# Attention's probabilities as TensorE's stationary operand, with V and a ones column streamed: queries on the partitions, outputs turned by matmuls with the identity

**Profiler page.** How to read it: one execution, slowest core, us unless ns; L and a number is a source line. 1 busy time by engine, 2 the same in 40 slices (tenths; PEclk the granted TensorE clock), 3 DMA queues, 4 the chain that set the end, 5 groups by cost and what they waited for, 6 DMA issues and landing times.

```text
span 3231.7 us, 50579 instructions; the slowest of 8 cores (3211.0 to 3231.7 us)
## 1 busy us (share of the span) xinstructions
PE 3021.4 (93%) x17216; PEld 1292.8 (40%) x17216; DVE 1412.5 (44%) x2191; ACT 1738.3 (54%) x2267; POOL 159.6 (5%) x282
## 2 busy tenths in 40 slices
PE   2988999999998999999999899999999889999998
PEld 0333344444443344444443234444444333344443
DVE  0655354442365544443155544444316554444422
ACT  2687882431377886243048788424206878823321
POOL 0001000000000100000000000000000000000000
PEclk9999999999998999999999899999999989999999
DMA  8452263434362325434436235343435422334332
GB/s 173 108 84 48 59 107 71 86 66 79 72 139 53 69 67 85 85 68 77 79 88 114 46 74 96 62 90 66 77 68 113 87 50 66 58 68 80 72 71 76
DMA packets 77203, 258.38 MB, mean 80 GB/s; under 512 B 17568, under 2 KB 27424, under 8 KB 58016
## 3 DMA queue, kind: packets, MB, share of 16 engines
q0 software_dynamic: 47968, 207.18, 37.5%
q1 hardware_dynamic: 28992, 47.97, 4.1%
HBM read 420.33 MB, written 41.94 MB: 143 GB/s over the span
## 4 chain that ended last, share of the span: by engine, by line
PE 83%; DVE 5%; issue 4%; ACT 4%; DMA 1%; SPq 1%; ACTq 0%; DVEq 0%
PE psall L840 14%; PE psall L827 13%; PE psall L689 11%; PE psall L777 10%; PE psall L648 7%; PE psall L747 6%; PE psall L787 5%; PE psall L811 3%; PE psall L695 3%; PE psall L583 3%; PE psall L643 2%; PE psall L758 2%; PE psall L536 1%; SPq L1522 1%; DMA xT_s<-xT 1%
## 5 line engine op out<-in xcount | busy, mean ns | idle before, releaser
L957 ACT ACTIVATE pring<-psall,sm_s 128x1024 bf16<-128x1024 f32 x480 | 529.1, 1115 | 84.0 <-PE psall L648 81.5
L689 PE MATMUL psall<-pring,arena 128*128 128x256 bf16 (+1 forms) x2560 | 518.8, 319 | 12.9 <-DVE raw L1203 7.3
L827 PE MATMUL psall<-hT_s,wring 128*128 128x512 bf16 x2048 | 464.1, 389 | 14.4 <-ACT hT_s L892 14.2
L840 PE MATMUL psall<-arena,wring 128*128 128x512 bf16 x2048 | 452.5, 379 | 0.0
L954 ACT ACTIVATE pring<-psall 128x1024 bf16<-128x1024 f32 x384 | 389.4, 1025 | 84.4 <-PE psall L648 82.4
L777 PE MATMUL psall<-hT_s,wring 128*128 128x512 bf16 x1536 | 362.8, 379 | 6.8 <-ACT rf L1045 6.8
L875 ACT ACTIVATE sqb<-xT_s 128x512 bf16<-128x512 f32 x144 | 90.0, 628 | 499.2 <-DVE xT_s L1371 443.8
L648 PE MATMUL psall<-arena 64*128 64x256 bf16 (+1 forms) x2560 | 344.0, 320 | 5.1 <-ACT pring L954 3.8
L1045 ACT ACTIVATE rf<-psall,sm_s 128x512 f32<-128x512 f32 x192 | 131.9, 689 | 348.6 <-PE psall L777 348.6
L827 PEld LDWEIGHTS psall<-hT_s,wring 128*128 128x128 bf16 x2048 | 204.4, 100 | 272.3 <-issue 60.0
L689 PEld LDWEIGHTS psall<-pring,arena 128*128 128x128 bf16 x2560 | 226.9, 99 | 212.3 <-issue 94.2
(11 more groups left out here) (122 smaller groups left out, 2769.0 us busy)
## 6 DMA issues: line engine op xcount, KB each, us to landing
wring<-w_ff POOLq DMA_DIRECT2D x64, 1024.0 KB, 8.2
wring<-w_mod POOLq DMA_DIRECT2D x48, 1024.0 KB, 12.6
wring<-w_gb POOLq DMA_DIRECT2D x48, 768.0 KB, 7.1
wring<-w_qkv POOLq DMA_DIRECT2D x28, 1024.0 KB, 8.7
nv<-stage SPq DMA_DIRECT2D x72, 256.0 KB, 2.2
nkT<-stage SPq DMA_DIRECT2D x72, 256.0 KB, 2.3
wring<-w_o POOLq DMA_DIRECT2D x8, 1024.0 KB, 8.5
nf<-rbx POOLq DMA_DIRECT2D x16, 448.0 KB, 6.7
```

Of the source, the lines that this page charges most:

```text
L689: mm = pe.matmul(ps[:, 4 + x, q0:q0 + n], v, pring[:, i % NP, x, o:o + n], start=st.first, stop=stop)
L827: mm = pe.matmul(bank(("F", l, j, h)), wv[:, k, j % 4 * 128:(j % 4 + 1) * 128], hT[:, k, h * 512:(h + 1) * 512], start=k == 0, stop=k == 7)
L840: mm = pe.matmul(bank(("E", l, c, h)), wv[:, j, :], arena[:, j * 1024 + h * 512:j * 1024 + (h + 1) * 512], start=j == 0, stop=j == 31)
L957: act.activation(out=pring[:, i % NP, :, :], in_=ps[:, 2 * (i % 2):2 * (i % 2) + 2, :], func=AF.Exp, bias=smc("mb", st.col), scale=0.125). ...
```

**Starting point.**

- median of 3 runs: 3220.71 us (3218.04 to 3223.17)
- profiled execution, time / span of its slowest core: 3232.76 / 3231.7 us
- PE / ACT / DVE busy, whole span: 3021.4 (93%) / 1738.3 (54%) / 1412.5 (44%) us
- chain that ended last: PE 83%, DVE 5%, issue 4%, ACT 4%
- second layer's attention, 936 to 1280 us: PE / ACT / DVE busy: 318.8 / 278.0 / 172.0 us, granted clock 0.97
- a stretch of its mix A, 980 to 1080 us: PE / ACT / DVE busy: 83.6 / 76.3 / 52.5 us, granted clock 0.90
- exponential of a step, without and with a bias column (L954, L957): 1025 and 1115 ns
- ACT on denominators, 936 to 1280 us (L973, L975, L976, L982): 38.8 us
- ACT on the full-width norms of A's outputs there (L1004, L1016): 10.6 us
- a load of 128x128 weights in the records (L536, L689; PEld): 96 to 98 ns

**Computes.**

```python
def blocked_attention(q, k, v):          # GQA (mix B), and both maps of mix A
    s = jnp.einsum('bqhgd,bkhd->bhgqk', qblk, k) * scale
    p = jax.nn.softmax(s, axis=-1).astype(v.dtype)
    return jnp.einsum('bhgqk,bkhe->bqhge', p, v)

def diff_attention(q, k, v, lam, lam_init, g_subln):       # mix A: V is 128 wide
    o1 = blocked_attention(q[:, :, :HA, None], k[:, :, :HA], v)[:, :, :, 0]
    o2 = blocked_attention(q[:, :, HA:, None], k[:, :, HA:], v)[:, :, :, 0]
    o = o1 - lam * o2
    return rmsnorm(o, g_subln) * (1.0 - lam_init)

# mix C, neighbourhood attention: V is 64 wide
p = softmax(concat([q k^T * scale + bias, q k_ctx^T * scale]))
o = p_lat @ v_lat + p_ctx @ v_ctx

y = gates[0] * (oa @ w_ba) + gates[1] * (ob @ w_bb) + gates[2] * (oc @ w_bc)
```

**Modification.** In the values of every mix, the probabilities of 128 queries become the weights and V, with one column of ones behind each head, streams: 129 columns in A, 65 in B and C, so that the outputs come with queries on the partitions and the denominators in a column of their own. VectorE takes reciprocals of these columns and multiplies them in; in A it also forms the difference, whose norm is now taken per query along the free axis. Four matmuls with the identity per unit ("T") turn the outputs back to features on the partitions, and VectorE copies them out. The fill plan is laid anew, with pieces of two matmuls instead of three and modulation blocks in two halves in four spare columns of bank 4; the squares of B's projections go from ScalarE to VectorE.

```diff
+    quarters = ((0, 2), (2, 4), (4, 6), (6, 8))
     for i, t in enumerate(V_LATE):
         plan[i].append(Fill("V", ("A", t), 0, 8, 5 - i))
-    for i, name in enumerate([("B", "k", 0, 0), ("B", "k", 0, 1)] + [("B", "q", j, h) for j in range(2) for h in range(2)]):
-        n = 2 + 12 * i
-        for m, (k0, k1) in enumerate(thirds):
+    tiles = [("B", "k", 0, 0), ("B", "k", 0, 1)] + [("B", "q", j, h) for j in range(4) for h in range(2)]
+    for i, name in enumerate(tiles):
+        n = 2 + 10 * i
+        for m, (k0, k1) in enumerate(quarters):
             plan[n + m].append(Fill("P", name, k0, k1, 7))
-        plan[n + 4].append(Fill("R", name, 0, 0, 7))
-        plan[n + 6].append(Fill("Q", name, 0, 0, 7))
-        plan[n + 9].append(Fill("M", mods.pop(0), 0, 0, 7))
-    n = NA + LAG
-    vs = [("V", ("C", t)) for t in range(8)]
-    for i, name in enumerate([("B", "q", j, h) for j in (2, 3) for h in range(2)]):
-        kind, other = vs.pop(0)
-        for m, (k0, k1) in enumerate(thirds):
-            plan[n + m].append(Fill("P", name, k0, k1, 7))
-            plan[n + 3 + m].append(Fill(kind, other, k0, k1, 6))
-        plan[n + 4].append(Fill("R", name, 0, 0, 7))
-        plan[n + 5].append(Fill("Q", name, 0, 0, 7))
+        plan[n + 5].append(Fill("R", name, 0, 0, 7))
+        plan[n + 7].append(Fill("Q", name, 0, 0, 7))
+        if 1 <= i < 9:
+            mod = mods.pop(0)
+            plan[n + 6].append(Fill("M", mod, 0, 2, 4))
+            plan[n + 8].append(Fill("M", mod, 2, 4, 4))
+    for g in range(8):
+        plan[DONE_AT[("A", g)] + 9].append(Fill("T", ("A", g), 0, 0, 7))
+    cs = [("V", ("C", t)) for t in range(8)] + [("P", ("C", d, j, h)) for j in range(4) for d in "kq" for h in range(2)]
+    n = NA + LAG + 1
+    for i, (kind, name) in enumerate(cs):
+        for m, (k0, k1) in enumerate(quarters):
+            plan[n + m].append(Fill(kind, name, k0, k1, 6 if i < 3 else (7, 6)[i % 2]))
+        n += 5 if i < 3 else 4
+        if i == 2:
+            n = 1 + 10 * len(tiles)
+    end = n
+    for mix in "BC":
+        for g in range(8):
+            at = DONE_AT[(mix, g)] + 3
+            while at < end and not (plan[at] and plan[at][0].kind in "PV" and plan[at][0].k0 == 2
+                                    and (at > 10 * len(tiles) or plan[at][0].bank == 6)):
+                at += 1
+            bank = 13 - plan[at][0].bank if plan[at] else 6 + g % 2
+            plan[at].append(Fill("T", (mix, g), 0, 0, bank))
...
-        def Vt(mix, kt, c0, c1):
-            o = VOFF + kt * 512
-            return arena[:, o + c0: o + c1]
-        def V_pairs(mix, kt, n):
-            o = VBOFF + kt * 192 if mix == "B" else VOFF + kt * 768
-            t = arena[:, o:o + 192 * n]
-            return bass.AP(t.tensor, t.offset, [list(t.ap[0]), [192, n], [128, 2], [1, 64]])
-        def V_ones(mix, kt, j, x):
-            o = (VBOFF + kt * 192 if mix == "B" else VOFF + kt * 768 + j * 192) + 64 * x
-            return arena[:, o:o + 128]
...
+        def V_and_one(mix, kt, j, x):
+            if mix == "A":
+                o = VOFF + kt * 520 + j * 130
+                return arena[:, o:o + 129]
+            o = (VBOFF + kt * 132 if mix == "B" else VOFF + kt * 528 + j * 132) + 66 * x
+            return arena[:, o:o + 65]
+        def value_sums(mix, x, c):
+            if mix != "A":
+                return ps[:, 4 + x, c * 65:c * 65 + 65]
+            return ps[:, 4 + x, c * 129:c * 129 + 129] if c < 3 else ps[:, 6, x * 129:x * 129 + 129]
+        def psum_view(bank, col, dims):
+            t = ps[:, bank, col:col + 1]
+            return bass.AP(t.tensor, t.offset, [list(t.ap[0])] + [list(d) for d in dims])
+        def part_view(t, dims):
+            return bass.AP(t.tensor, t.offset, [list(t.ap[0])] + [list(d) for d in dims])
...
+        def wait_values_read(pe, l, mix, g):
+            if mix == "A":
+                pe.wait_ge(RAW.sem, RAW.at(l, mix, g))
+            else:
+                pe.wait_ge(AND.sem, AND.at("q", l, mix, g))
...
-                    stop = st.last and o + n == 512
-                    for x in range(2):
-                        v = Vt(mix, kt, st.j * 128, st.j * 128 + 128) if mix == "A" else V_ones(mix, kt, st.j, x)
-                        mm = pe.matmul(ps[:, 4 + x, q0:q0 + n], v, pring[:, i % NP, x, o:o + n], start=st.first,
-                                       stop=stop)
-            for i in which:
-                st = STEPS[i]
-                for kt, q0, n, o in st.parts if st.mix == "A" else ():
-                    for x in range(2):
-                        mm = pe.matmul(ps[64 * x:64 * x + 64, 6, q0:q0 + n], (cones if kt >= 8 else ones)[:, 0:64],
-                                       pring[:, i % NP, x, o:o + n], start=st.first, stop=st.last and o + n == 512)
-            mm.then_inc(PVD.sem, PVD.done(*[(l, i) for i in which]))
+                    for c in range(q0 // 128, (q0 + n) // 128):
+                        e = o + c * 128 - q0
+                        for x in range(2):
+                            opens = c == 0 or mix == "A" and c == 3 and x == 0
+                            closes = (kt, q0, n, o) == st.parts[-1] and (
+                                c == 3 and (mix != "A" or x == 1) or mix == "A" and c == 2)
+                            mm = pe.matmul(value_sums(mix, x, c), pring[:, i % NP, x, e:e + 128],
+                                           V_and_one(mix, kt, st.j, x), start=st.first and opens, stop=st.last and closes)
+                mm.then_inc(PVD.sem, PVD.done((l, i)))
...
+            elif f.kind == "T":
+                mix, g = f.name
+                pe.wait_ge(AND.sem, AND.at("q", l, mix, g))
+                for c in range(4):
+                    mm = pe.matmul(out[:, c * 128:(c + 1) * 128], sqb[:, 2 + g % 2, c * 128:(c + 1) * 128], identb[:, :],
+                                   start=True, stop=True)
+                mm.then_inc(AUX.sem, AUX.done(("T", l, mix, g)))
...
-        def act_unit_ln(act, l, mix, g):
-            r = rs[:, 0 if mix == "A" else g % 2, :]
-            act.wait_ge(PVD.sem, PVD.at(l, UNIT_END[(mix, g)]))
...
-            if mix == "A":
-                act.activation(out=r, in_=ps[:, 6, :], func=AF.Ln).then_inc(LND.sem, LND.done(("den", l, mix, g)))
-            else:
-                act.activation(out=r[0:64, :], in_=ps[64:128, 4, :], func=AF.Ln)
-                act.activation(out=r[64:128, :], in_=ps[0:64, 5, :], func=AF.Ln).then_inc(
-                    LND.sem, LND.done(("den", l, mix, g)))
-        def act_unit_recip(act, l, mix, g):
...
-            act.activation(out=r, in_=r, func=AF.Exp, scale=-1.0).then_inc(RCP.sem, RCP.done((l, mix, g)))
         def act_unit_square(act, l, g):
             act.wait_ge(AND.sem, AND.at("d", l, g))
-            if g >= 2:
-                act.wait_ge(AUX.sem, AUX.at("S", l, g - 2))
-            act.activation(out=sqb[:, 2 + g % 2, :], in_=rs[:, 1, :], func=AF.Square).then_inc(
-                SQD.sem, SQD.done(("sub", l, g)))
+            act.activation(out=rs[:, 1, :], in_=rs[:, 0, :], func=AF.Square).then_inc(SQD.sem, SQD.done(("sub", l, g)))
+        def act_unit_ln(act, l, g):
+            act.wait_ge(AND.sem, AND.at("ss", l, g))
+            act.activation(out=ss[:, g % 2, :], in_=ss[:, g % 2, :], func=AF.Ln, bias=epsl[:, l:l + 1],
+                           scale=1.0 / (128 * gain_a(l) ** 2)).then_inc(LND.sem, LND.done(("sub", l, g)))
+        def act_unit_rstd(act, l, g):
+            act.wait_ge(LND.sem, LND.at("sub", l, g))
+            act.activation(out=ss[:, g % 2, :], in_=ss[:, g % 2, :], func=AF.Exp, scale=-0.5).then_inc(
+                RSD.sem, RSD.done(("sub", l, g)))
...
-        def dve_unit_copy(dve, l, mix, g):
+        def dve_unit_mod(dve, l, mix, g):
+            for f in UNIT_MODS[l].get((mix, g), ()):
+                dve_mod(dve, l + f.name[0], f.name[1], f.bank, 508)
+        def dve_unit_read(dve, l, mix, g):
+            p = g % 2
             dve.wait_ge(PVD.sem, PVD.at(l, UNIT_END[(mix, g)]))
-            if mix == "A":
-                dve.tensor_copy(out=raw[:, 0, :], in_=ps[:, 4, :])
-                dve.tensor_copy(out=raw[:, 1, :], in_=ps[:, 5, :]).then_inc(RAW.sem, RAW.done((l, mix, g)))
-            else:
-                dve.tensor_copy(out=raw[0:64, g % 2, :], in_=ps[0:64, 4, :])
-                dve.tensor_copy(out=raw[64:128, g % 2, :], in_=ps[64:128, 5, :]).then_inc(
-                    RAW.sem, RAW.done((l, mix, g)))
...
+            if mix != "A":
+                r = rr[:, p, :]
+                dve.reciprocal(r.rearrange("p (x c) -> p x c", x=2), psum_view(4, 64, ((512, 2), (65, 4)))).then_inc(
+                    AND.sem, AND.done(("r", l, mix, g)))
+                dve_unit_mod(dve, l, mix, g)
+                if g >= 2:
+                    dve.wait_ge(AUX.sem, AUX.at("T", l, mix, g - 2))
+                else:
```

(156 more changed lines are left out.)

183 lines of the change are left out of this document (49 added, 134 removed).

**After the run.** The kernel now needs 8.6% less time.

The changed kernel takes 2942.77 us (2942.12 to 2945.96, 4 runs) against 3220.71 us: a ratio of 0.9139, 95% interval 0.9121 to 0.9157, 278 us less. The forecast was 3070 us, range 2985 to 3170. The profiled execution took 2945.96 us, its slowest core's span is 2944.9. The spans of the changed kernel's eight cores lie between 2935.2 and 2944.9 us, their mean granted clocks between 0.992 and 0.995 (before: 0.977 to 0.985).

What follows compares the result with a forecast made beforehand. TensorE's nearly full queue was taken to bound attention, ScalarE's exponentials close behind. Values and denominators save 44 us a layer, turns cost 6, square sums return 2: about 40, 160 in all, less 10 for the clock: 3070 us, range 2985 to 3170.

Steps and rivals of the forecast that it cites:

- TensorE's sum: Attention: TensorE's nearly full queue shortens by streaming 65 or 129 columns and dropping A's denominators; net about 40 us a layer.
- The price of a pair of load and matmul: Values in attention: each weight load seems hidden, so a pair costs 33 ns for 65 columns, 61 ns for 129.
- The strongest way to slower: Values: loads not hidden behind short matmuls, near 98 ns a pair, 50 us a layer, 3420 us; slower overall given 0.11.
- The saving of values: Attention steps: A from 0.77 to 0.49 us with denominators, B or C from 0.43 to 0.27; 44 us a layer.
- The turns: Four added 128-column matmuls in each of 24 units cost 6 us; dropped square sums return 2.
- ScalarE's relief: ScalarE loses denominators' logarithms and reciprocals and A's full-width norms, some 45 us a layer, letting A follow TensorE.
- the last term of the sum: With less work TensorE may wait more often and stay longer at the lower clock; 10 us taken back.

**Why the prediction missed, and what the change really did.**

The direction was right and the time was not: the kernel went from 3220.7 to 2942.8 us, under the forecast range of 2985 to 3170, and the gain of 278 us is nearly twice the 150 forecast.

**The main cause** is what was forecast, TensorE's sum: values and denominators went from 0.87 to 0.55 us in a step of mix A, and values from 0.54 to 0.34 in B. With as much of this time put back into the changed kernel, by issuing three quarters of the value matmuls twice (0.89 us in A, 0.53 in B), it took 3121.9 us, in one execution: 179 us of the 278.

**The price of a pair of load and matmul** was forecast at 33 ns for 65 columns and 61 ns for 129. Differences of timeline rows give 31 ns (0.25 us for eight more) and 57 ns (0.34 us for six more): right for the one, 4 ns too high for the other. The Trainium skill, "TensorE: Matmul & The Clock Gate", section "Back-to-back issue gap", puts a sustained stream of such pairs at about 81 ns each for 128 columns. The rows of this case give 57 ns for 129 columns with a load before every matmul, and the measurement decides. The strongest way to slower that was named, loads that aren't hidden, 98 ns a pair and 3420 us, did not occur.

**The saving of values** was forecast at 44 us a layer, read from 0.77 to 0.49 and from 0.43 to 0.27. The rows show 0.32 and 0.20 less a step, 26 + 27 = 53 us; with the columns put back 45 of it counted. So the total came out right, in part by luck: the steps were sized too small, and not all of their time counts.

**The turns**, forecast at 6 us a layer, occupy 5.2 us from their starts to the next (1.4, 2.0 and 1.8 us in A, B and C). **ScalarE's relief**, forecast at 45 us of work a layer, was 48 (1738.3 to 1546.8 us busy). But the prediction priced it at nothing of its own; with 35 of these 48 us put back, as operations on data that nobody reads, the changed kernel took 3010.8 us, 68 more. With the columns back as well, they are worth only 16 us (3138.1 against 3121.9). The shorter TensorE's queue, the more ScalarE's load counts: columns are worth 127 us with ScalarE loaded and 179 without.

**The step that failed** is the last term of the sum: "With less work TensorE may wait more often and stay longer at the lower level; I take back 10 us for it." The opposite happened, and gave back some 74 us in mix A alone, by the estimate that follows. There TensorE's idle time fell from 16.3 to 4.5 us a layer, 47 us over four, and its time at 1.2 GHz from 20.5 to 1.7 us; the mean clock rose from 0.98 to 0.99. What the lower clock cost can be read between cores of the kernel before: A takes 137.0 and 137.2 us a layer on two with 13.7 us at 1.2 GHz and 139.5 on one with 20.5, 0.35 us for each. By that the 19 us less are worth some 7 a layer, 27 over four, an estimate. The terms for A don't close exactly: 26 us of values, 12 of waits and 7 of clock, less some 5 for turns and for 16 more matmuls of projections, are 40, and A gained 35; so they are known to a few us each.

The prediction read a clock of 0.63 in a stretch of A and did not ask what the waits hung on: fills of rotation (L729), square sums of B's projections (L733) and of the norm (L738), put in at fixed places in TensorE's order, each behind a chain through ScalarE or VectorE. The kernel before has these waits (us in total, times, longest):
```profile
PE psall L729 <- DVE tmpb L1265: 20.3, 11, 3.1
...
PE psall L733 <- DVE rf L1254: 12.1, 8, 1.7
PE psall L738 <- ACT sqb L988: 10.8, 16, 1.0
PE psall L738 <- ACT rf L999: 10.4, 6, 2.3
```

The change shortened these chains (the squares of B's projections went to VectorE, the norm's sums no longer pass TensorE, the denominators need no logarithm) and moved the fills a step or more back. The prediction left the re-planned fills out of its sum altogether.

The layout and the plan of fills belong together. The new plan of fills in the kernel before changed next to nothing (3216.2 us, ratio 0.9990): TensorE then waited 66.5 us behind ScalarE's squares. The old plan in the changed kernel cost 101 us (3043.9), with 22.8 us of waits and 19.6 us of half clock in each A. And with the columns and three quarters of ScalarE's work both put back, the new layout and plan still took only 3138.1 us, 78 less than the kernel before with the new plan. Going back in this order, 179 us of the gain are columns, 16 us ScalarE's relief while TensorE's queue is long, 78 us the rest of the new layout, and some 4 us the plan alone; in another order the shares are others, as 127 against 179 us for the columns and 101 against 4 for the plan show. That the 78 us come from shortened chains is the reading of the waits, which fell from 16.7 to 2.0 us in each A, and of the half clock with them, from 14.8 to 1.7; no chain was put back by itself, and how the 78 us divide among them stays open.

In B 26 us a layer came, where values give 16: 37 of the 196 matmuls of projections between steps left B for A and C (from starts, 0.215 to 0.226 us each, 8 us). For the same reason C gained only 6, where values give 11: 21 such matmuls came to it, 4.5 us.

**What to carry to other kernels.**

Price a narrow matmul with its own weight load by the difference of two rows with unequal counts; here 65 columns with a fresh 128x128 load cost 31 ns, so it paid to make the operand with fewer columns the streaming one, even at a load per matmul. Where helpers sit at fixed places of an in-order queue, ask of each wait which chain it hangs on and how long that chain is: a re-planned order was worth 101 us with short chains and 4 us with long ones. Count waits together with the clock that they cost, and expect a second engine's load to gain weight as soon as the first engine's queue shortens.

**What the runs showed of the hardware that was not expected.**

A load with a matmul of one column took about as long at the lower level of the clock as at the higher, 27 and 26 ns. The timeline of TensorE in the kernel before, in a stretch of mix A with a mean granted clock of 0.63 (start us, us, line):
```profile
1038.09 1.04 PE L689 MATMUL psall<-pring,arena 128*128 128x256 bf16 x4
1039.06 0.64 PE L695 MATMUL psall<-pring,ones 128*64 128x256 bf16 x4
...
1040.17 1.01 PE L536 MATMUL psall<-cs,wring 128*128 128x1 bf16 x32
1041.04 1.01 PE L689 MATMUL psall<-pring,arena 128*128 128x256 bf16 x4
```

Values of 4 x 256 columns take 0.97 us here to the next start, against 0.54 at the full clock, so this is the lower level; the 32 pairs take 0.87 us, 27 ns each. Sixteen such pairs in the changed kernel, at a clock of 1.00, take 0.42 us (964.50 to 964.92 in the timeline), 26 ns each. The Trainium skill, "TensorE: Matmul & The Clock Gate", section "Wait — 56ns, not 53.3ns?", says that start to start never falls below about 25 ns however few the columns; the trace agrees, and shows the same floor with a load before every matmul.

A load that lasts 98 ns in the records cost little that can be seen with 129 columns: 57 ns a pair, against 53.8 for the columns alone at 2.4 GHz.
